# Three expert loads ahead of the load that waits for the gathers, ranking and mask from PSUM, positions from two products

## The chip, the core and the metric

The kernel runs on one core of a Trainium2 chip. The metric is the time of one execution on the device, in microseconds (us). Several executions are timed and their median is given. The engines are PE (TensorE, matrix products, with PEld for its weight loads), DVE (VectorE), ACT (ScalarE), POOL (GpSimd) and SP (SyncE). SP computes nothing here: it issues the transfers that bring weights from HBM to SBUF. Each engine runs its own program in the order in which it is written, and the engines wait for one another through semaphores.

## The reference, cut to what matters

Two blocks follow one another on 256 tokens of width 1024, all in float32. The first has a retention layer, a sparse-attention layer and two feed-forward layers. The second has a spatial gate, windowed attention, and at its end a mixture of 16 experts in which each expert chooses its tokens. The change touches only that last part:

```python
cap = max(1, CAPACITY_FACTOR * N // N_EXPERTS)          # 2 * 256 // 16 = 32
logits = jnp.einsum('bnd,de->bne', h, w_router)
aff = jax.nn.softmax(logits, axis=-1)
top_w, top_idx = lax.top_k(jnp.swapaxes(aff, 1, 2), cap)   # each expert takes its 32 best tokens
xe = jax.vmap(lambda hb, ib: hb[ib])(h, top_idx)
g = jnp.einsum('becd,edf->becf', xe, w_gate)
u = jnp.einsum('becd,edf->becf', xe, w_up)
y = jnp.einsum('becf,efd->becd', jax.nn.silu(g) * u, w_down)
```

The 16 experts have three matrices each, 1024x2048, 1024x2048 and 2048x1024, 24 MB in float32 for one expert. The result of each expert is weighted with the token's share and added to the token's row.

## The kernel before, in words

**Weights.** SP issues all weight transfers in one queue, in the order of its program (lines 474 to 588). The dense layers come first, in units of 1 MB. Then come the experts: `load_expert(g)` (line 496) issues load g, 2 MB, of which there are 12 for each expert (`E_UNITS`, 4 of gate, 4 of up, 4 of down), 192 in all. Load g goes into slot g mod 11 (`ERING` = 11, `e_slots`, line 451). The slots lie where earlier stages kept their data, so that each of the first 11 loads waits for the end of some earlier use. Slot 9 lies over the tokens, and load 9 waits for `h2lo_ev`, which POOL raises when it has made the low parts of the normalized tokens (line 2480). Slot 10 lies over those high and low parts themselves, which the gathers read: load 10 waits for `xe_mm` at 16, all gathers done. Load 10 carries the third down unit of expert 0. From load 11 on, load g waits for `e_used` at g - 10: PE has used up the unit that lay in the slot.

**Experts on PE.** `expert(e)` (line 1305) runs unit 0 to 11 of one expert: for each unit it waits until the load has landed, does 16 matmul records (eight instructions) and raises `e_used` by one. Units 0 to 7 are gate and up (line 1328), units 8 to 11 are down (line 1357). Expert 0's first product needs the gathered tokens. `gather(j)`, line 1277, picks the tokens of half of the experts for one of the 8 chunks of the width, as a product with a matrix `pick` of zeros and ones. Gathers 0 to 3 stand ahead of expert 0, gathers 4 to 7 after its unit 0, 8 to 11 after unit 2 and 12 to 15 after unit 4 (`GATHERS`, line 50).

**The router.** The shares of the 16 experts are turned by PE so that each expert has a row of 256 shares in PSUM (line 1263, `r_tr` at 1). DVE copies them to SBUF as `work` (line 2350) and finds the 32 largest of each row: four times a maximum of eight (line 2353) and a replacement of these eight by -1 (line 2354). What is below zero after that is the mask of the chosen tokens (line 2355). PE turns the mask back (line 1267), DVE copies it (line 2358), and three products give each chosen token its place in its expert's list (lines 1273 to 1275): a triangular matrix times the mask of each token half, and a matrix of ones times the first half's mask, added to the second half. From the places DVE makes `pick` (line 2374). Every step of DVE waits for the one before it (`step`, `r_seq`).

**Beside it.** ACT writes the scaled tokens and their high parts (lines 1775 and 1776), and POOL subtracts for the low parts (line 2480) at the same time as DVE ranks. After gather 15 POOL also issues a transfer of 512 KB, the final gain.

Of the kernel before, what the change touches and what calls it, by code (L numbers as in the profile page):

```python
# [9 lines left out]
ALU = mybir.AluOpType  # L10
# [5 lines left out]
T = 256  # L16
# [20 lines left out]
EXPERTS = 16  # L37
CAP = 2 * T // EXPERTS
# [8 lines left out]
ERING = 11  # L47
E_UNITS = 12
E_LOADS = E_UNITS * 16
# [67 lines left out]
LN_END = 6  # L117

R_ROOT, R_NEG, R_AFF = 1, 4, 6
R_MASK = R_AFF + 2 + 2 * (CAP // 8)  # L120
R_MASKT = R_MASK + 1

IN2_ORDER = [4, 5, 6, 7, 12, 13, 0, 1, 2, 3, 8, 9, 10, 11] + list(range(14, 22))
# [2 lines left out]
def program(nc, a, out):  # L126

    ctx = ExitStack()
    with ctx:
# [28 lines left out]
        ones = sb("ones", [P, P])  # L158
# [23 lines left out]
        ps = ctx.enter_context(nc.psum_tensor("ps", [P, 8, 512], F32))  # L182
# [18 lines left out]
        def tab(name):  # L201
            o, n = TABS[name]
            return tabs[:, o:o + n]
# [78 lines left out]
        e_small = smalls[:, 0:128].rearrange("p (a n) -> p a n", a=2)  # L282
        rank_work = sq[:, 0:2, :]
# [127 lines left out]
        r_pos = sem("router_pos")  # L411
# [63 lines left out]
        def _(sp):  # L475
# [97 lines left out]
                load_expert(g)  # L573
            sp.wait_ge(h2lo_ev, 4)
            load_expert(9)
            for g in (ERING, ERING + 1):
                sp.wait_ge(e_used, g - ERING + 1)
                load_expert(g)
            sp.wait_ge(xe_mm, 16)
            load_expert(10)  # L580
            for g in range(ERING + 2, E_LOADS):
                sp.wait_ge(e_used, g - ERING + 1)
                load_expert(g)

# [83 lines left out]
        def _(pe):  # L668
# [601 lines left out]

            pe.wait_ge(r_seq, R_MASKT)
            m = [e_small[:, 1, t * EXPERTS:(t + 1) * EXPERTS] for t in range(2)]
            pe.matmul(ps[:, 4, 0:EXPERTS], tab("tri"), m[0], start=True, stop=True)
            pe.matmul(ps[:, 4, EXPERTS:2 * EXPERTS], ones[:], m[0], start=True, stop=False)
            pe.matmul(ps[:, 4, EXPERTS:2 * EXPERTS], tab("tri"), m[1], start=False, stop=True).then_inc(r_pos, 1)

            def gather(j):

# [523 lines left out]
        def _(dve):  # L1802
# [521 lines left out]
            def step(ins):  # L2324
                seq[0] += 1
                ins.then_inc(r_seq, 1)
                dve.wait_ge(r_seq, seq[0])
# [19 lines left out]

            dve.wait_ge(r_tr, 1)
            work = rank_work[0:EXPERTS, 0, :]
            step(dve.tensor_copy(work, ps[0:EXPERTS, 5, 0:T]))  # L2350
            top = e_small[0:EXPERTS, 0, 32:40]
            for _r in range(CAP // 8):
                step(dve.max(top, work))
                step(dve.match_replace(work, top, work, -1.0))
            step(dve.tensor_scalar(rank_work[0:EXPERTS, 1, :], work, 0.0, None, ALU.is_lt))
            assert seq[0] == R_MASK
            dve.wait_ge(r_tr, 2)
            step(dve.tensor_copy(e_small[:, 1, 0:32], ps[:, 7, 0:32]))
# [240 lines left out]
```

## Time and profile before

| What | Value |
| --- | --- |
| times of three executions | 2045.26, 2047.32, 2049.45 us, median 2047.32 |
| span of the profiled execution, first to last instruction | 2045.0 us |
| PE busy | 1619.0 us (79%) |
| DVE busy | 735.9 us (36%) |
| ACT busy | 571.3 us (28%) |
| POOL busy | 134.9 us (7%) |
| read from HBM | 595.50 MB, 293 GB/s over the span |

The page gives the span of the profiled execution alone; which of the three times it belongs to is not given. All three lie above the span. The busy shares are averages over two very different parts: the dense layers, about 1120 us, in which PE is nearly always busy, and the experts, about 920 us. Times inside the span are counted from its start. In the rows, `x16` is the number of instructions in a group, `[... <-...]` the idle time of the engine before it and what ended it.

### The profile page before, as it was taken

How to read it: one execution, taken by the hardware profiler on the slowest of the kernel's cores; microseconds unless marked ns; L12 is line 12 of the kernel's file. 1: busy time of each engine (PE TensorE's matmuls, PEld its weight loads, DVE VectorE, ACT ScalarE, POOL GpSimd, SP SyncE). 2: the span in 40 equal slices, each digit the busy share in tenths (PEclk: the TensorE clock that was granted, in tenths of full speed). 3: DMA queues.
4: the chain of work that ended last, by engine and by line, in shares of the span. 5: the costliest groups of instructions: out<-in, count | busy, mean ns of one | idle time of the engine just before them, and what ended most of it. 6: DMA issues, size and time to landing. Idle time of an engine off the chain costs nothing.

```text
span 2045.0 us, 26879 instructions
## 1 busy us (share of the span) xinstructions
PE 1619.0 (79%) x11591; PEld 1110.1 (54%) x11591; DVE 735.9 (36%) x1046; ACT 571.3 (28%) x952; POOL 134.9 (7%) x127
## 2 busy tenths in 40 slices
PE   7999999989889999999998856565556566656654
PEld 7899999988468999897897311111111111111111
DVE  6556755573647755667755200000000000000000
ACT  4455544443765444445664000000000000000000
POOL 1001100000321300001300000000000000000000
PEclk9999999989999999999999977888787877877788
DMA  9545595548694655363267899999999999999997
GB/s 328 187 142 171 119 254 184 185 159 254 252 317 140 218 185 184 104 186 124 83 252 283 353 428 427 428 428 427 428 427 428 428 428 428 428 427 428 428 428 312
DMA packets 155164, 604.33 MB, mean 296 GB/s; under 512 B 6670, under 2 KB 107207, under 8 KB 127255
## 3 DMA queue, kind: packets, MB, share of 16 engines
q1 hardware_dynamic: 146224, 587.23, 73.4%
q10 hardware_dynamic: 7704, 11.24, 1.8%
q0 software_dynamic: 1136, 4.40, 1.7%
q8 instruction: 78, 1.28, 0.2%
q14 instruction: 22, 0.18, 0.0%
HBM read 595.50 MB, written 4.20 MB: 293 GB/s over the span
## 4 chain that ended last, share of the span: by engine, by line
PE 53%; DMA 34%; DVE 6%; another core or an unknown queue 4%; ACT 3%; issue 1%; SPq 0%; POOL 0%; ACTq 0%; DVEq 0%
PE ps L705 19%; PE ps L774 11%; DMA arena<-in_w_exp_gate 5%; DMA arena<-in_w_exp_down 5%; DMA dense_ring<-in_w_exp_up 5%; DMA dense_tables<-in_w_exp_down 5%; PE ps L1328 4%; PE ps L759 3%; DMA late_expert_slots<-in_w_exp_gate 2%; DMA arena<-in_w_exp_up 2%; DMA residual_normed_squares<-in_w_exp_up 2%; DMA late_expert_slots<-in_w_exp_down 2%; DMA dense_tables<-in_w_exp_up 2%; DMA dense_ring<-in_w_exp_gate 2%; PE ps L1357 2%
## 5 line engine op out<-in xcount | busy, mean ns | idle before, releaser
L705 PE MATMUL ps<-split_operands 128*128 128x256 f32 x3504 | 430.3, 284 | 6.3 <-DVE split_operands L610 3.7
L610 DVE TENSOR_TENSOR split_operands<-dense_ring,split_operands 128x1024 fp32r<-128x1024 f32 x282 | 343.5, 1260 | 241.0 <-ACT split_operands L602 240.7
L705 PEld LDWEIGHTS ps<-split_operands 128*128 128x128 f32 x3504 | 424.0, 192 | 8.1 <-DVE split_operands L610 4.3
L602 ACT ACTIVATE split_operands<-dense_ring 128x1024 fp32r<-128x1024 f32 x290 | 290.6, 1050 | 318.1 <-PE ps L705 153.0
L2402 DVE TENSOR_TENSOR arena<-arena,ps 128x512 f32<-128x512 f32 x16 | 11.0, 688 | 574.2 <-PE ps L1328 574.2
L1783 ACT ACTIVATE arena<-ps 128x512 f32<-128x512 f32 x16 | 9.6, 597 | 584.8 <-PE ps L1328 584.8
L774 PE MATMUL ps<-split_operands 128*128 128x256 f32 x1248 | 151.6, 283 | 2.7 <-DVE split_operands L620 2.7
L774 PEld LDWEIGHTS ps<-split_operands 128*128 128x128 f32 x1248 | 150.2, 192 | 4.7 <-DVE split_operands L620 3.5
L774 PE MATMUL ps<-hidden_split,split_operands 128*128 128x256 f32 x960 | 118.6, 283 | 0.8 <-DVE split_operands L610 0.8
L774 PEld LDWEIGHTS ps<-hidden_split,split_operands 128*128 128x128 f32 x960 | 116.6, 192 | 1.0 <-DVE split_operands L610 1.0
L2410 DVE TENSOR_TENSOR tabs<-ps,tabs 128x512 f32<-128x512 f32 x16 | 11.1, 692 | 270.3 <-PE ps L1357 270.3
L1787 ACT ACTIVATE tabs<-ps 128x256 f32<-128x256 f32 x16 | 6.2, 385 | 297.7 <-PE ps L1340 297.7
L1328 PE MATMUL ps<-dense_ring,arena 128*32 128x512 f32 x304 | 51.9, 816 | 41.3 <-DMA dense_ring<-in_w_exp_gate 26.3
L1328 PE MATMUL ps<-late_expert_slots,arena 128*32 128x512 f32 x304 | 50.3, 794 | 38.1 <-DMA late_expert_slots<-in_w_exp_up 24.8
L1357 PE MATMUL ps<-arena 128*32 128x512 f32 x320 | 46.1, 701 | 36.3 <-DMA arena<-in_w_exp_down 33.2
L1328 PE MATMUL ps<-arena,residual_normed_squares 128*32 128x512 f32 x288 | 47.0, 784 | 28.5 <-DMA arena<-in_w_exp_gate 18.3
L1328 PE MATMUL ps<-dense_ring,residual_normed_squares 128*32 128x512 f32 x304 | 46.7, 743 | 28.9 <-DMA dense_ring<-in_w_exp_gate 18.6
L1328 PE MATMUL ps<-arena 128*32 128x512 f32 x256 | 42.5, 797 | 33.5 <-DMA arena<-in_w_exp_gate 16.9
L759 PE MATMUL ps<-split_operands 128*128 128x512 f32 x288 | 65.7, 389 | 0.0
L1357 PE MATMUL ps<-late_expert_slots,arena 128*32 128x512 f32 x256 | 44.0, 820 | 24.4 <-DMA late_expert_slots<-in_w_exp_down 22.0
L1357 PE MATMUL ps<-dense_ring,arena 128*32 128x512 f32 x224 | 38.2, 815 | 30.4 <-DMA dense_ring<-in_w_exp_down 29.6
L2487 POOL COPY small_weights<-tabs 128x256 f32<-128x256 f32 x16 | 6.4, 402 | 823.5 <-PE ps L1340 809.1
(353 smaller groups left out, 1821.9 us busy)
## 6 DMA issues: line engine op xcount, KB each, us to landing
dense_ring<-in_ffn_w_in SPq DMA_DIRECT2D x44, 1024.0 KB, 5.2
late_expert_slots<-in_w_exp_up SPq DMA_DIRECT2D x22, 2048.0 KB, 50.2
dense_ring<-in_w_exp_gate SPq DMA_DIRECT2D x21, 2048.0 KB, 50.1
arena<-in_w_exp_gate SPq DMA_DIRECT2D x20, 2048.0 KB, 49.5
arena<-in_w_exp_down SPq DMA_DIRECT2D x20, 2048.0 KB, 50.1
dense_ring<-in_w_exp_up SPq DMA_DIRECT2D x17, 2048.0 KB, 50.1
late_expert_slots<-in_w_exp_down SPq DMA_DIRECT2D x16, 2048.0 KB, 50.1
arena<-in_w_exp_up SPq DMA_DIRECT2D x14, 2048.0 KB, 50.5
```

The costliest lines, as they stand in the source:

```text
L602: act.activation(w_hi[:, n % 2, c], ring[U % RING][:, c], ACT.Copy).then_inc(hi_ready, 1)
L610: dve.tensor_tensor(w_lo[:, n % 2, c], ring[U % RING][:, c], w_hi[:, n % 2, c], ALU.subtract).then_inc(lo_ready, 1)
L705: mm = pe.matmul(ps[:, bank, b * T:b * T + T], left, right, start=k == 0 and i == 0, stop=k == 7 and i == 2)
L759: mm = pe.matmul(ps[:, banks[t], :], x[:, 4 * half + k, t * P:t * P + P], w[:, k, :], start=half == 0 and k == 0 and i == 0, stop=half == ...
L774: mm = pe.matmul(acc_chunk(banks, b), w[:, c, b * P:b * P + P], v[:, c, :], start=first and c == 0 and i == 0 and b % 2 == 0, stop=last an ...
L1328: mm = pe.matmul(ps[32 * j:32 * j + 32, bank, :], xe(k)[:, e * CAP:(e + 1) * CAP], sl[:, c, 512 * j:512 * j + 512], start=k == 0, stop=k == 7)
L1357: mm = pe.matmul(ps[32 * g:32 * g + 32, 6, :], e_hidT[:, m * P + 32 * (w - 8):m * P + 32 * (w - 8) + 32], sl[:, m, 512 * half:512 * half + ...
L1783: act.activation(e_silu, ps[:, 4, :], ACT.Silu).then_inc(e_act, 1)
L1787: act.activation(e_pT, ps[:, 7, 0:T], ACT.Copy).then_inc(ep_ev, 1)
L2402: dve.tensor_tensor(e_hid, e_silu, ps[:, 5, :], ALU.mult).then_inc(e_hset, 1)
L2410: dve.tensor_tensor(e_y, ps[:, 6, :], g2h, ALU.mult).then_inc(ed_ev, 1)
L2487: pool.tensor_copy(pcur, p.unsqueeze(2).to_broadcast([P, 2, 4, CAP])).then_inc(cur_set, 1)
```

## The change

Three edits. SP issues loads 13, 14 and 15, which wait for `e_used` at 3, 4 and 5, before load 10 rather than after it. DVE no longer copies the turned shares: the first maximum and the first replacement read them from PSUM, the replacement writes `work`, and the mask is now the comparison of `work` with the shares in PSUM (what was replaced is smaller than its share). The positions come from two products: the triangular matrix times both masks at once, 32 columns, and the ones times the first mask, added to columns 16 to 31.

```diff
-R_MASK = R_AFF + 2 + 2 * (CAP // 8)
+R_MASK = R_AFF + 1 + 2 * (CAP // 8)
@@ SP
-            for g in (ERING, ERING + 1):
+            for g in range(ERING, ERING + 5):
                 sp.wait_ge(e_used, g - ERING + 1)
                 load_expert(g)
             sp.wait_ge(xe_mm, 16)
             load_expert(10)
-            for g in range(ERING + 2, E_LOADS):
+            for g in range(ERING + 5, E_LOADS):
@@ PE
-            pe.matmul(ps[:, 4, 0:EXPERTS], tab("tri"), m[0], start=True, stop=True)
-            pe.matmul(ps[:, 4, EXPERTS:2 * EXPERTS], ones[:], m[0], start=True, stop=False)
-            pe.matmul(ps[:, 4, EXPERTS:2 * EXPERTS], tab("tri"), m[1], start=False, stop=True).then_inc(r_pos, 1)
+            pe.matmul(ps[:, 4, 0:2 * EXPERTS], tab("tri"), e_small[:, 1, 0:2 * EXPERTS], start=True, stop=False,
+                      skip_group_check=True)
+            pe.matmul(ps[:, 4, EXPERTS:2 * EXPERTS], ones[:], m[0], start=False, stop=True,
+                      skip_group_check=True).then_inc(r_pos, 1)
@@ DVE
-            step(dve.tensor_copy(work, ps[0:EXPERTS, 5, 0:T]))
+            shares = ps[0:EXPERTS, 5, 0:T]
             top = e_small[0:EXPERTS, 0, 32:40]
             for _r in range(CAP // 8):
-                step(dve.max(top, work))
-                step(dve.match_replace(work, top, work, -1.0))
-            step(dve.tensor_scalar(rank_work[0:EXPERTS, 1, :], work, 0.0, None, ALU.is_lt))
+                left = work if _r else shares
+                step(dve.max(top, left))
+                step(dve.match_replace(work, top, left, -1.0))
+            step(dve.tensor_tensor(rank_work[0:EXPERTS, 1, :], work, shares, ALU.is_lt))
```

SP's queue at the place of the first edit, as the difference of the two programs. The rows are loads 11 and 12, then 13 to 15 (added above, taken away below), load 10 between them, and loads 16 to 19. A row names the tensor that holds the slot and the semaphore that the load waits for; `expert_used` is `e_used`.

```order
 L506 DMA arena<-in_w_exp_down 128x4096 [waits expert_used]
 L506 DMA dense_tables<-in_w_exp_gate 128x4096 [waits expert_used]
+L506 DMA arena<-in_w_exp_gate 128x4096 [waits expert_used]
+L506 DMA dense_ring<-in_w_exp_gate 128x4096 [waits expert_used]
+L506 DMA arena<-in_w_exp_gate 128x4096 [waits expert_used]
 L506 DMA late_expert_slots<-in_w_exp_down 128x4096 [waits xe_mm]
-L506 DMA arena<-in_w_exp_gate 128x4096 [waits expert_used]
-L506 DMA dense_ring<-in_w_exp_gate 128x4096 [waits expert_used]
-L506 DMA arena<-in_w_exp_gate 128x4096 [waits expert_used]
 L506 DMA dense_ring<-in_w_exp_up 128x4096 [waits expert_used] x2
 L506 DMA late_expert_slots<-in_w_exp_up 128x4096 [waits expert_used] x2
```

Load 10 has moved behind three loads that wait only for PE's units.

DVE in the ranking, before. `small_weights` holds the eight maxima, `residual_normed_squares` the tensor `work` and the mask.

```order
L2350 COPY residual_normed_squares<-ps 16x256 [waits router_tr,router_seq]
L2353 MAX small_weights<-residual_normed_squares 16x8 [waits router_seq]
L2354 MATCH_REPLACE residual_normed_squares<-small_weights,residual_normed_squares 16x256 [waits router_seq]
...
L2355 TENSOR_SCALAR residual_normed_squares<-residual_normed_squares 16x256 [waits router_seq]
L2358 COPY small_weights<-ps 128x32 [waits router_tr,router_seq]
```

The copy is the first of ten steps between the turned shares and the turned mask. And now, DVE at the same place:

```order
L2355 MAX small_weights<-ps 16x8 [waits router_tr,router_seq]
L2356 MATCH_REPLACE residual_normed_squares<-small_weights,ps 16x256 [waits router_seq]
...
L2357 TENSOR_TENSOR residual_normed_squares<-residual_normed_squares,ps 16x256 [waits router_seq]
L2360 COPY small_weights<-ps 128x32 [waits router_tr,router_seq]
```

The copy is gone, and the mask is another instruction with a PSUM operand.

## Rows read from the trace of the kernel before

**Rows 1.** Page, part 2: busy tenths of the DMA engines, 40 slices of 51.1 us

```profile
DMA  9545595548694655363267899999999999999997
```

**Rows 2.** Windows of the stream: PE, PEld, DVE, ACT, POOL busy, clock, DMA share, GB/s

```profile
1200.00:1600.00 400.00, 235.58 (x1396) 51.27 (x1396) 13.12 (x19) 6.49 (x13) 2.42 (x6) 0.81 1.01 428
1600.00:2000.00 400.00, 241.39 (x1410) 52.88 (x1402) 14.50 (x21) 6.88 (x14) 2.82 (x7) 0.80 1.01 428
```

**Rows 3.** Timeline of SP's queue (start us, us, line): loads 9, 11, 12 and 10

```profile
1118.66 0.33 SPq L506 DMA_DIRECT2D residual_normed_squares<-in_w_exp_down  x1
1128.72 0.33 SPq L506 DMA_DIRECT2D arena<-in_w_exp_down  x1
1132.69 0.33 SPq L506 DMA_DIRECT2D dense_tables<-in_w_exp_gate  x1
1142.19 0.33 SPq L506 DMA_DIRECT2D late_expert_slots<-in_w_exp_down  x1
```

**Rows 4.** Windows around the first units of expert 0, columns as in rows 2

```profile
1125.00:1131.00 6.00, 6.00 (x41) 3.34 (x43) 2.36 (x6) 0.00 (x0) 0.00 (x0) 0.77 0.28 68
1135.00:1140.00 5.00, 5.00 (x46) 2.23 (x44) 1.95 (x4) 0.60 (x1) 0.00 (x0) 1.00 0.97 393
1140.00:1145.00 5.00, 5.00 (x48) 2.90 (x48) 1.95 (x4) 0.00 (x0) 0.57 (x1) 1.00 0.52 147
```

**Rows 5.** Timeline of DVE and POOL during the ranking

```profile
1113.51 0.41 DVE L2350 COPY residual_normed_squares<-ps 16x256 f32<-16x256 f32 x1 [0.55 <-PE ps L1263]
1113.70 4.93 POOL L2480 TENSOR_TENSOR split_operands<-residual_normed_squares,split_operands 128x512 fp32r<-128x512 f32 x4 [83.72 <-ACT split_operands L1776]
1113.95 0.42 DVE L2353 MAX8 small_weights<-residual_normed_squares 16x8 f32<-16x256 f32 x1
1117.79 0.98 DVE L2355 TENSOR_SCALAR residual_normed_squares<-residual_normed_squares 16x256 f32<-16x256 f32 x1
```

**Rows 6.** Chain of waits at the positions (start us, us): first two products

```profile
1119.58 0.61 PE ps L1273 x2
1120.18 0.43 PE ps L1274 x2
```

**Rows 7.** Groups of DVE instructions by line and shape: busy us, mean ns | idle

```profile
L2402 DVE TENSOR_TENSOR arena<-arena,ps 128x512 f32<-128x512 f32 x16 | 11.0, 688 | 574.2 <-PE ps L1328 574.2
L1826 DVE TENSOR_TENSOR residual_normed_squares<-residual_normed_squares 128x512 f32<-128x512 f32 x12 | 8.3, 692 | 4.6 <-ACT residual_normed_squares L1490 3.9
L1912 DVE TENSOR_TENSOR arena<-ps,tabs 128x256 f32<-128x256 f32 x8 | 3.3, 414 | 0.0
L2132 DVE TENSOR_SCALAR residual_normed_squares<-residual_normed_squares,mod 128x256 f32<-128x256 f32 x8 | 2.6, 346 | 0.0
```

**Rows 8.** Timeline of PE: gathers (L1287), units 0, 2, 4 and 10 of expert 0

```profile
1122.11 3.78 PE L1287 MATMUL ps<-hidden_split,split_operands 128*128 128x256 f32 x16 [1.07 <-DVE hidden_split L2374]
1125.82 2.83 PE L1328 MATMUL ps<-arena,residual_normed_squares 128*32 128x512 f32 x16
1128.58 2.19 PE L1287 MATMUL ps<-hidden_split,split_operands 128*128 128x256 f32 x16
1132.44 1.90 PE L1328 MATMUL ps<-arena 128*32 128x512 f32 x16
1138.14 1.90 PE L1328 MATMUL ps<-arena,residual_normed_squares 128*32 128x512 f32 x16
1153.34 1.90 PE L1357 MATMUL ps<-late_expert_slots,arena 128*32 128x512 f32 x16
```

**Rows 9.** Windows where the granted clock fell and rose, columns as in rows 2

```profile
1117.00:1118.00 1.00, 0.00 (x0) 0.00 (x0) 0.93 (x4) 0.98 (x2) 1.00 (x2) 0.73 0.95 410
1127.00:1128.00 1.00, 1.00 (x8) 0.20 (x4) 0.00 (x0) 0.00 (x0) 0.00 (x0) 0.65 0.00 0
```

**Rows 10.** Timeline of PE: last two units of the last expert

```profile
2028.73 3.61 PE L1357 MATMUL ps<-dense_ring,arena 128*32 128x512 f32 x16 [2.81 <-DMA dense_ring<-in_w_exp_down]
2033.61 1.92 PE L1357 MATMUL ps<-arena 128*32 128x512 f32 x16 [1.28 <-DMA arena<-in_w_exp_down]
```

## The prediction

> **What bounds the kernel now.** I read the page's slices first [rows 1]: from slice 23 on, about 1180 us, the DMA engines are busy nine tenths or more to the last slice. Two windows of 400 us each confirm it [rows 2]: 428 GB/s, while PE is busy 59 and 60 per cent. The experts' weights, 192 loads of 2048 KB, are read once each, 4.9 us of transfer apiece (2.097 MB by 428 GB/s). So from the moment at which this stream no longer breaks, the end is fixed by bytes. What matters lies before it: when the stream starts, and each opening in it. The windows just ahead [rows 4] show two openings. From 1125 to 1131 us only 68 GB/s move, so 6 x (1 - 68/428) = 5.0 us of transfer are lost; from 1140 to 1145 us 147 GB/s, so 5 x (1 - 147/428) = 3.3 us are lost (by the DMA share, 0.52, it would be 2.4 us). Between them, 1135 to 1140 us, 393 GB/s: 0.4 us.
>
> SP's queue says why [rows 3]. Load 9 is issued at 1118.66 us. Load 11 needs the slot of load 0, and goes at 1128.72, when PE has done the first unit of expert 0. Load 12 goes at 1132.69 after the second unit. Then SP stands before load 10, whose slot holds the operands of the gathers, until 1142.19; loads 13, 14 and 15, whose slots had been free from about 1134.3, 1138.2 and 1140.0 us (the ends of units 2, 3 and 4 [rows 8]), stand behind it. Load 11 flows from about 1130.3 us, 1.6 us after its issue, and 11 and 12 are through at about 1140.1: the second opening is the wait for load 10 seen from the DMA's side. The first opening is the chain that leads to unit 0: ranking on DVE, the mask, its transposes, the positions, the picks, gathers 0 to 3, unit 0. It bounds because load 11 has nothing else to wait for.
>
> **Part 1, three loads ahead of load 10.** With no other edit, 13 goes at 1134.3, 14 at 1138.2, 15 at 1140.0 and 10 at 1142.2. Loads 11 and 12 keep the engines busy until 1140.1, 5.8 us after load 13's issue, against the 1.6 us that an issue needs to flow; load 14 is 6.8 us ahead of its turn. The second opening closes: **-3.3 us**, at least -2.4 (the share), at most -3.7 (with the 0.4 us beside it). What is moved later is load 10, now sixth in the stream after 11 to 15. Its transfer is through six times 4.9 us after 1130.3, or 1159.7, plus 1.2 us for the 512 KB of the final gain, which POOL issues at the same time: about 1161 us. PE wants it for unit 10 at 1153.34 [rows 8], so PE stands there some 7.5 us where it did not. Behind that wait nothing runs dry: loads 16 to 20 need only units 5 to 9, which precede unit 10, so five loads, 24.5 us of transfer, are queued when PE stops; load 21, which needs unit 10, is due in the stream near 1185 us. PE needs 1.9 us a unit, 3.6 at the lower clock [rows 8, 10], against the stream's 4.9, and catches up within an expert. Price on the end: nothing, covered by that queue; without the cover every us of PE's wait would count.
>
> **Part 2, ranking from PSUM.** The copy of the 16x256 shares leaves: 0.41 us of DVE, 1113.51 to 1113.95 with its handover [rows 5], so -0.44. The first maximum and the first replacement now read PSUM. MAX8 reads SBUF in 0.42 us [rows 5]. No row has it on PSUM; the nearest pair is a 128x512 TENSOR_TENSOR, 692 ns from SBUF and 688 with a PSUM operand [rows 7], so I take 0 for the two, with 0.13 us at most. The Trainium skill ("VectorE: DVE Perf Modes", section "The TRN2 errata") gives a PSUM read 62 cycles more of fixed cost than an SBUF read; by that the two reads would give back an estimated 0.13 us. The 692 and 688 ns speak against it.
>
> The mask: TENSOR_SCALAR on 16x256 took 0.98 us, from 1117.79 to 1118.77, though a TENSOR_SCALAR of 256 elements elsewhere takes 346 ns [rows 5, 7]. POOL's four subtractions end at 1118.63, 0.14 us ahead of it. I read that as DVE standing behind POOL for a shared way into SBUF. MAX8, which reads one operand from SBUF, ran at its 0.42 us beside the same POOL work. The Trainium skill ("SBUF — State Buffer", "Who interferes with whom") has VectorE share a port pair with GpSimd in its two-port modes, and leaves an instruction with one SBUF input outside them free; by that rule the new mask does not wait. The new mask is a TENSOR_TENSOR with one operand in PSUM; 128x256 of that form takes 414 ns [rows 7]. That is **-0.57 us**. The other end is a mask that still ends with POOL: 0. I take -0.57, since the new form is that of the row.
>
> **Part 3, two products.** Three products follow one another, 0.61, 0.43 and about 0.43 us on the chain [rows 6]; they are weight loads of 128x128, with 16 columns behind each. One goes: -0.43. The first now streams 32 columns in place of 16, twice; the lower bound for that is 0, the upper 0.1 us; I take 0.03, so **-0.40**. The step that prepares the offsets on DVE (0.18 us) stays beside the products, 1.0 us instead of 1.5: covered.
>
> **Sum.** Parts 2 and 3 bring unit 0 forward by 0.44 + 0.57 + 0.40 = 1.4 us. Load 9 is not moved (it waits for POOL's last subtraction), so the first opening shrinks from 5.0 to 3.6 us, and everything of part 1 is 1.4 us earlier with the same margins. Nothing else on the chain is late: POOL's low parts, which the gathers also need, are there at 1118.63, two us before the gathers' new start near 1120.7. Together -3.3 - 1.4 = **-4.7 us**. Against the profiled span of 2045.0 us that is 2040.3. The three times have a median of 2047.32, 2.3 us above that span, some of it around the span and some the spread of 4.2 us between them; I take the difference over to the median: **2042.6 us**, 0.23 per cent less.
>
> **The clock.** PE's granted clock is at its lower level, 1.2 of 2.4 GHz, while the first gathers and most of unit 0 run: the first sixteen products take 3.78 us, the later sixteens 2.19, and unit 0 2.83, later units 1.90 [rows 8]. It fell between 1117 and 1118 us, while PE stood idle, and rose between 1127 and 1128 us, with PE busy [rows 9]. If it rises with the work, 1.4 us earlier, my sum stands. If it rises at the old moment, 1.4 us more of work run at half speed and 0.7 us are given back. If it rises soon after the gathers begin, up to 3.78 - 2.19 + 2.83 - 1.90 = 2.5 us are won on top.
>
> **Rivals.**
> 1. The loads work, the mask still ends with POOL. For it: the old mask did. Against it: MAX8 with its one SBUF input did not wait. Gain 3.3 + 0.4 = 3.7 us: 2043.6. Chance 0.14.
> 2. The clock comes back sooner: up to 2.5 us more, 2040.1 to 2042. For it: less idle time ahead of the gathers. Against it: PE still stands idle for most of 4.4 us. Chance 0.14.
> 3. The tail or the early gathers fall at the lower clock: the last unit took 1.92 us in this trace, the same work 3.61 one step before [rows 10]; +1.7 us gives 2044.3, and with the 0.7 us above 2045.0. Chance 0.17.
> 4. The second opening stays, and the three loads do not do what they say: load 13 would have to be issued after 1138.5, 1.6 us before load 12 is through, so unit 2 would have to end 4.2 us later than it did. Nothing in the trace delays it; unit 2 follows unit 1 on PE without a gather between them. Gain 1.4 us: 2045.9. Chance 0.04.
> 5. Slower, by load 10's place. If queued transfers share the engines instead of going in turn, load 10 lands with loads 16 to 20, near 1185 us; PE ends unit 10 at 1187, load 21 flows 1.6 us after that, and the stream loses about 4 to 6 us, against 4.7 won: up to 2048.6, and 2052 if further units then follow at the lower clock's 3.6 us. It decides as soon as PE waits for load 10 longer than the 24.5 us queued behind. Against it: in the tail, where PE waits for each load, units start 4.88 us apart, one load after the other [rows 10]. Chance 0.05.
>
> **How the numbers follow.** The forecast, 2041.5 to 2043.6 around 2042.6, has the remaining 0.46. A difference of about 0.2 per cent, 4.1 us, is what a measurement of this kernel can tell from no change, so the limit lies at 2043.2, only 0.6 us above my number. Faster: three quarters of the forecast's own 0.46, all of rival 2, and a third of rivals 1 and 3: 0.35 + 0.14 + 0.10 = 0.59. Slower by over 4.1 us: a part of rival 5 and the spread of the times: 0.03. Same: 0.38. The range takes in rival 2 at its best and rival 3 with rival 1's loss, and the 2 us by which the old times spread to either side of their median: 2039.8 to 2046.3.
>
> **What would show it.** Load 13's issue before 1134 us and load 10's near 1141. No 5 us window under 400 GB/s from the start of load 11 on. A wait of PE ahead of expert 0's unit 10, for load 10, of 6 to 9 us, with the stream unbroken beside it. The mask at about 0.41 us; the first MAX8 and replacement at 0.42 to 0.48. Two products in about 1.05 us. Unit 0 finished 1.4 us earlier, counted from the transposes of the shares. The prediction is wrong if 428 GB/s is not kept through expert 0, if the mask ends with POOL, or if the span moves by less than the two openings do.

## The result, and the profile after

Over 20 executions of each kernel the changed one has a median of **2046.44 us** and the kernel before 2051.15 us. The ratio is **0.9977**, with a 95% interval of 0.9967 to 0.9988: 4.7 us less, between 2.5 and 6.8. The forecast difference was 4.7 us. The forecast time, 2042.6 us, was not reached: 2046.44 lies 0.14 us above the upper end of the range, 2046.3. The difference came out as forecast, and to the tenth of a us that is luck, since the interval is 4.3 us wide; the level from which it was taken did not. The kernel before had shown 2047.32 us as the median of three executions and has 2051.15 over twenty, which lie between 2045.26 and 2060.43. The three known times are among these twenty: the lowest, the sixth and the eighth from below.

The profiled execution of the changed kernel took 2047.58 us, with a span of 2045.8 us, so 1.8 us lie around the span. Set beside the 2045.0 us of before, the span has grown by 0.8 us. The two traces therefore have to be taken apart before they say anything on the change. I cut both at three marks: the start of the turning of the shares (L1263), the start of gather 4, which is the end of unit 0, and the start of PE's last unit.

| Stretch | before | after | difference |
| --- | --- | --- | --- |
| start to the turning of the shares (dense part) | 1113.01 | 1117.02 | +4.01 |
| turning to the end of unit 0 | 15.57 | 13.17 | -2.40 |
| end of unit 0 to PE's last unit (the stream) | 905.03 | 901.46 | -3.57 |
| PE's last unit to the end (the tail) | 11.39 | 14.15 | +2.76 |
| span | 2045.0 | 2045.8 | +0.8 |

The change touches only the second and third stretch, which are 5.97 us shorter together. The first and the last differ although their code is the same.

The page of the changed kernel, part 2, the row that answers to [rows 1]:

```profile
DMA  9545595548684655363366999999999999999996
```

Its timeline of SP's queue, the answer to [rows 3], with load 9, 11, 12, then the three moved loads, then load 10:

```profile
1122.67 0.33 SPq L506 DMA_DIRECT2D residual_normed_squares<-in_w_exp_down  x1
1130.32 0.33 SPq L506 DMA_DIRECT2D arena<-in_w_exp_down  x1
1134.29 0.33 SPq L506 DMA_DIRECT2D dense_tables<-in_w_exp_gate  x1
1136.01 0.33 SPq L506 DMA_DIRECT2D arena<-in_w_exp_gate  x1
1139.99 0.33 SPq L506 DMA_DIRECT2D dense_ring<-in_w_exp_gate  x1
1141.70 0.33 SPq L506 DMA_DIRECT2D arena<-in_w_exp_gate  x1
1143.80 0.33 SPq L506 DMA_DIRECT2D late_expert_slots<-in_w_exp_down  x1
```

Load 13 goes 1.7 us after load 12, where SP had stood 9.5 us before load 10. Windows of the changed kernel, columns as in [rows 2], the answer to [rows 4]:

```profile
1127.00:1133.00 6.00, 6.00 (x47) 3.86 (x50) 3.33 (x8) 0.00 (x0) 0.00 (x0) 0.90 0.68 238
1133.00:1148.00 15.00, 15.00 (x132) 6.90 (x128) 5.45 (x10) 0.60 (x1) 0.96 (x2) 1.00 1.00 425
1148.00:1163.00 15.00, 5.78 (x50) 1.82 (x42) 1.38 (x2) 0.39 (x1) 0.40 (x1) 0.86 1.01 425
```

The first opening now loses 6 x (1 - 238/428) = 2.7 us, where it lost 5.0 (both windows lie around the issue of load 11). After it the stream is whole: 425 GB/s over the 30 us in which the second opening lay. Timeline of DVE and POOL in the changed kernel, the answer to [rows 5]; POOL's row ends at 1122.63:

```profile
1117.52 0.42 DVE L2355 MAX8 small_weights<-ps 16x8 f32<-16x256 f32 x1 [0.55 <-PE ps L1263]
1117.71 4.92 POOL L2482 TENSOR_TENSOR split_operands<-residual_normed_squares,split_operands 128x512 fp32r<-128x512 f32 x4 [83.73 <-ACT split_operands L1777]
1118.05 0.40 DVE L2356 MATCH_REPLACE8 residual_normed_squares<-small_weights,ps 16x256 f32<-16x256 f32 x1
1118.48 0.42 DVE L2355 MAX8 small_weights<-residual_normed_squares 16x8 f32<-16x256 f32 x1
1121.36 0.41 DVE L2357 TENSOR_TENSOR residual_normed_squares<-residual_normed_squares,ps 16x256 f32<-16x256 f32 x1
```

The maximum takes 0.42 us from PSUM and 0.42 from SBUF, and the mask is over at 1121.77, 0.86 us before POOL is. The chain of waits at the positions, the answer to [rows 6], and PE's timeline, the answer to [rows 8]: gathers 0 to 3, unit 0, the next gathers, and unit 10 behind its wait.

```profile
1122.56 0.64 PE ps L1273 x2
1123.20 0.41 PE ps L1275 x2
```

```profile
1124.68 3.73 PE L1288 MATMUL ps<-hidden_split,split_operands 128*128 128x256 f32 x16 [1.07 <-DVE hidden_split L2376]
1128.33 1.92 PE L1329 MATMUL ps<-arena,residual_normed_squares 128*32 128x512 f32 x16
1130.19 2.19 PE L1288 MATMUL ps<-hidden_split,split_operands 128*128 128x256 f32 x16
...
1164.92 1.08 PE L1358 MATMUL ps<-late_expert_slots,arena 128*32 128x512 f32 x4 [9.79 <-DMA late_expert_slots<-in_w_exp_down]
```

The gathers ran at the lower clock as before, but unit 0 did not: 1.92 us in place of 2.83. And the tail, the answer to [rows 10], with the last eight products behind it, which took 1.99 us in the trace of before:

```profile
2026.77 3.64 PE L1358 MATMUL ps<-dense_ring,arena 128*32 128x512 f32 x16 [3.81 <-DMA dense_ring<-in_w_exp_down]
2031.65 3.64 PE L1358 MATMUL ps<-arena 128*32 128x512 f32 x16 [1.24 <-DMA arena<-in_w_exp_down]
...
2036.11 3.68 PE L1299 MATMUL ps<-tabs 64*128 64x512 f32 x8 [0.81 <-DVE tabs L2412]
```

### The profile page after: what moved, and what is told of

Same layout as the page of the kernel before. It is cut to its first block, busy times and chain, and to the rows that moved or that the text cites. A ratio compares the mean times of both kernels' runs of the same rounds, so it can differ in the third digit from the quotient of the medians.

```text
span 2045.8 us, 26874 instructions
## 1 busy us (share of the span) xinstructions
PE 1621.9 (79%) x11589; PEld 1113.9 (54%) x11589; DVE 735.3 (36%) x1045; ACT 571.7 (28%) x952; POOL 134.9 (7%) x127
## 4 chain that ended last, share of the span: by engine, by line
PE 53%; DMA 34%; DVE 6%; another core or an unknown queue 3%; ACT 3%; issue 1%; ACTq 0%; DVEq 0%
PE ps L705 19%; PE ps L774 11%; DMA dense_ring<-in_w_exp_gate 7%; DMA arena<-in_w_exp_down 5%; DMA late_expert_slots<-in_w_exp_up 5%; PE ps L1329 5%; DMA late_expert_slots<-in_w_exp_down 3%; PE ps L759 3%; DMA dense_ring<-in_w_exp_down 2%; DMA late_expert_slots<-in_w_exp_gate 2%; DMA arena<-in_w_exp_gate 2%; DMA dense_tables<-in_w_exp_gate 2%; DMA dense_ring<-in_w_exp_up 2%; DMA residual_normed_squares<-in_w_exp_gate 2%; PE ps L1150 2%
## 5 line engine op out<-in xcount | busy, mean ns | idle before, releaser
L1358 PE MATMUL ps<-arena 128*32 128x512 f32 x320 | 54.9, 819 | 35.1 <-DMA arena<-in_w_exp_down 33.5
L1329 PE MATMUL ps<-dense_ring,arena 128*32 128x512 f32 x304 | 51.8, 815 | 33.3 <-DMA dense_ring<-in_w_exp_gate 20.3
L1329 PE MATMUL ps<-late_expert_slots,residual_normed_squares 128*32 128x512 f32 x256 | 39.3, 742 | 31.7 <-DMA late_expert_slots<-in_w_exp_up 19.3
L1329 PE MATMUL ps<-arena 128*32 128x512 f32 x256 | 40.6, 766 | 28.7 <-DMA arena<-in_w_exp_gate 16.7
L1329 PE MATMUL ps<-arena,residual_normed_squares 128*32 128x512 f32 x288 | 40.2, 681 | 25.8 <-DMA arena<-in_w_exp_gate 16.4
```

Source lines behind the costliest of these rows:

```text
L1329: mm = pe.matmul(ps[32 * j:32 * j + 32, bank, :], xe(k)[:, e * CAP:(e + 1) * CAP], sl[:, c, 512 * j:512 * j + 512], start=k == 0, stop=k == 7)
L1358: mm = pe.matmul(ps[32 * g:32 * g + 32, 6, :], e_hidT[:, m * P + 32 * (w - 8):m * P + 32 * (w - 8) + 32], sl[:, m, 512 * half:512 * half + ...
```

## The experiments

Theory: the time is that of the turning of the shares, plus the chain to unit 0, plus a stream of fixed bytes and its openings, plus the tail. Rivals: the parts of the change overlap; the late load 10 costs something; the difference lies in the clock alone. All traces are cut at the same marks, because the dense part moves the whole span by up to 9 us between executions. Ratios are to the kernel before, timed in the same set: its median was 2046.44 us beside the loads alone and the ranking alone, 2050.85 beside the four kernels from load 10 after 20 to both, and 2050.19 beside the last three. So medians of different sets are not to be compared with one another; the ratios are, and they can differ by 0.0006 from the quotient of two medians.

| Kernel | turning | to end of unit 0 | stream | tail | median us | ratio (95%) |
| --- | --- | --- | --- | --- | --- | --- |
| before | 1113.01 | 15.57 | 905.03 | 11.39 | 2051.15 | |
| changed | 1117.02 | 13.17 | 901.46 | 14.15 | 2046.44 | 0.9977 (0.9967 to 0.9988) |
| loads alone | 1113.89 | 15.58 | 901.07 | 14.16 | 2043.01 | 0.9988 (0.9976 to 1.0) |
| ranking and products alone | 1117.79 | 13.12 | 904.97 | 13.32 | 2047.57 | 1.0001 (0.9991 to 1.0012) |
| mask against zero | 1115.66 | 15.34 | 901.25 | 11.35 | one execution | |
| mask, two SBUF operands | 1112.83 | 15.14 | 901.38 | 11.35 | one execution | |
| load 10 after 20 | 1122.20 | 13.34 | 907.20 | 14.26 | 2053.2 | 1.0008 (0.9993 to 1.0024) |
| busy in the ranking | 1120.46 | 12.59 | 901.34 | 11.41 | 2045.83 | 0.9972 (0.9956 to 0.9989) |
| busy in the tail | 1117.74 | 12.99 | 901.18 | 11.39 | 2045.28 | 0.997 (0.9953 to 0.9988) |
| both | 1117.39 | 12.55 | 901.97 | 11.39 | 2046.5 | 0.9973 (0.9955 to 0.9991) |
| busy at the norms | 1112.08 | 13.36 | 901.32 | 11.34 | 2041.21 | 0.9957 (0.994 to 0.9973) |
| busy at all | 1114.37 | 12.59 | 901.29 | 11.35 | 2040.9 | 0.9949 (0.9933 to 0.9965) |
| changed, once more | 1113.56 | 12.96 | 901.18 | 14.10 | 2044.56 | 0.9967 (0.9954 to 0.998) |

### The loads alone

```diff
-            for g in (ERING, ERING + 1):
+            for g in range(ERING, ERING + 5):
@@
-            for g in range(ERING + 2, E_LOADS):
+            for g in range(ERING + 5, E_LOADS):
```

> Only the order of the loads is changed: 13, 14 and 15 ahead of load 10; ranking, mask and products are those of before. Theory (the stream's openings add up): the second opening (147 GB/s in the trace of before) is gone, the first stays at about 5.0 us; the stretch from the turning of the shares to the start of PE's last unit is 3.3 to 3.7 us shorter than the 920.6 us of before, or about 917; unit 0 ends 15.6 us after the turning, as before, give or take the clock. Time 3.3 us (0.16%) below before. PE stands 7 to 10 us ahead of unit 10. Rival (the gain of the whole change came from the ranking and the clock): 920.6 us as before, ratio 1.000.

The stream takes 901.07 us, 3.96 less than before, and unit 0 ends at 15.58, as before. Together the turning to PE's last unit takes 916.65 us, where about 917 was expected. PE waits 9.78 us ahead of unit 10, within the 7 to 10 expected. The time is 0.12% lower, and the interval reaches 1.0, so the time alone would not have shown it. Windows of this kernel: the first opening is there, 6 x (1 - 126/428) = 4.2 us in this window, the second is not.

```profile
1127.00:1133.00 6.00, 6.00 (x48) 2.89 (x44) 3.06 (x7) 0.00 (x0) 0.00 (x0) 0.87 0.43 126
1133.00:1148.00 15.00, 15.00 (x136) 6.81 (x128) 4.74 (x9) 0.60 (x1) 0.96 (x2) 1.00 0.99 420
```

### Ranking, mask and products alone

```diff
-            for g in range(ERING, ERING + 5):
+            for g in (ERING, ERING + 1):
@@
-            for g in range(ERING + 5, E_LOADS):
+            for g in range(ERING + 2, E_LOADS):
```

(The difference is to the changed kernel.)

> Ranking and mask from PSUM and two products, with the loads in the order of before. Theory: mask in 0.41 us, unit 0 ends 14.2 us after the turning of the shares (15.6 less 1.4), 13.2 if the clock rises early; the second opening stays at about 3.3 us of lost transfer; from the turning to PE's last unit 919.2 us, or 918.2 with the early clock. Time 1.4 us (0.07%) below before, which the times cannot tell from no change. Rival (the two parts overlap, so that either alone gives most of the gain): 916 us or less here and in the run with the loads alone.

Unit 0 ends at 13.12 us, the early-clock case, and the stream takes 904.97 us, as before. The two parts overlap little if at all: 2.45 and 3.96 us alone are 6.41, and together they give 5.97 in the first trace of the changed kernel and 6.46 in the second, further down. The time does not show this part: it is level with before, 1.0001, and 2.45 us would be a ratio of 0.9988, just below the interval. This trace is the one with the longest dense part so far, but that does not explain a median of eleven. The gain of this part is therefore shown in the stretch and not in the time. Its second opening is the old one, with the 147 GB/s of before:

```profile
1143.00:1148.00 5.00, 5.00 (x49) 2.48 (x51) 1.96 (x4) 0.00 (x0) 0.57 (x1) 1.00 0.52 147
```

### What the mask waited for

Two kernels, one execution each. In the first the mask is again the comparison with zero:

```diff
-            step(dve.tensor_tensor(rank_work[0:EXPERTS, 1, :], work, shares, ALU.is_lt))
+            step(dve.tensor_scalar(rank_work[0:EXPERTS, 1, :], work, 0.0, None, ALU.is_lt))
```

> The changed kernel with one instruction put back: the mask is the TENSOR_SCALAR that compares work with zero, both in SBUF. It starts 0.44 us earlier against POOL's four subtractions than it did before the change. Theory (DVE stood behind POOL): it ends within 0.15 us of the end of POOL's last subtraction again, so it lasts 0.44 us longer than the 0.98 us of before, about 1.4 us. Rival (the instruction is slow by itself): 0.98 us again. Second rival (nothing but chance): about 0.35 us, as the same form took elsewhere.

In the second the shares are copied to SBUF, and the mask reads both operands there:

```diff
-            shares = ps[0:EXPERTS, 5, 0:T]
+            shares = sq[0:EXPERTS, 4, :]
+            step(dve.tensor_copy(shares, ps[0:EXPERTS, 5, 0:T]))
```

> The changed kernel with the shares copied to SBUF first (0.44 us more on the chain), and the mask a TENSOR_TENSOR of two SBUF operands instead of one in SBUF and one in PSUM. It starts where the mask of before started, while POOL still subtracts. Theory A (what counts is the number of operands in SBUF): it stands behind POOL as the old mask did and takes 0.8 to 1.0 us. Theory B (only TENSOR_SCALAR stands behind POOL): 0.41 us. The first maximum and replacement read SBUF here and PSUM in the changed kernel: 0.42 and 0.40 us in both if the place of the operand costs nothing.

The mask in the first and in the second, from their timelines of DVE:

```profile
1120.00 1.42 DVE L2357 TENSOR_SCALAR residual_normed_squares<-residual_normed_squares 16x256 f32<-16x256 f32 x1
1117.61 1.12 DVE L2358 TENSOR_TENSOR residual_normed_squares<-residual_normed_squares 16x256 f32<-16x256 f32 x1
```

Counted from the turning of the shares, POOL's subtractions end at 5.60 to 5.63 us in all four traces. The mask against zero starts at 4.34 and takes **1.42 us**, to 5.76; in the kernel before it started at 4.78 and took 0.98, to 5.76 as well. It ends with POOL wherever it starts. With two SBUF operands it takes 1.12 us, to 5.90, where 0.8 to 1.0 us was expected. With one operand in PSUM it takes 0.41. So the instruction was not slow by itself, and TENSOR_SCALAR is not the only one that waits: a TENSOR_TENSOR with two SBUF operands stood behind POOL as well, and the same TENSOR_TENSOR with one of them in PSUM did not, nor did MAX8 or the replacement. By the rule of the Trainium skill ("SBUF — State Buffer", "Who interferes with whom"), two SBUF inputs contend with a GpSimd instruction that reads SBUF; the trace agrees, with 1.12 against 0.41 us.

The two traces also say how the savings depend on one another. With the mask against zero the copy is gone and the positions come from two products, yet the gathers start only 0.44 us sooner than before (8.66 us after the turning, before 9.10), and unit 0 ends at 15.34, 0.23 sooner. What the copy's removal saves is lost again in the wait for POOL, and the clock rose no sooner than before. So of the 2.40 us by which unit 0 ends sooner in the changed kernel, all but 0.23 hang on the one edit of the mask, in one execution.

### Load 10 without loads queued behind it

```diff
-            for g in range(ERING, ERING + 5):
+            for g in range(ERING, ERING + 10):
@@
-            for g in range(ERING + 5, E_LOADS):
+            for g in range(ERING + 10, E_LOADS):
```

> The changed kernel with load 10 moved further back, behind loads 11 to 20 instead of 11 to 15. Load 21 needs unit 10, and unit 10 needs load 10, so no load at all is queued behind it. Theory (what made the wait for load 10 free was the five loads queued behind it): the stream runs dry from the end of load 10's transfer until load 21 flows, 2.4 us of landing, 1.7 us of unit 10 and 1.6 us until it flows, 5.7 us; PE waits ahead of unit 10 for some 35 us; PE's last unit starts 907 us after the end of unit 0 instead of the 901.1 to 901.5 of the kernels with load 10 after 15; time 0.25 to 0.3% above the changed kernel, so level with or 0.05% above the kernel before. Rival (the place of load 10 does not matter, the stream refills): 901.3 us, 0.2% below before.

The stream takes 907.20 us, 5.74 more than in the changed kernel, where 5.7 was expected, and the ratio is 0.3% above the changed kernel's, as expected. Timeline of PE and SP, and windows, of this kernel:

```profile
1194.58 3.64 PE L1358 MATMUL ps<-late_expert_slots,arena 128*32 128x512 f32 x16 [34.09 <-DMA late_expert_slots<-in_w_exp_down]
1200.32 0.33 SPq L506 DMA_DIRECT2D arena<-in_w_exp_down  x1
```

```profile
1190.00:1195.00 5.00, 0.42 (x4) 0.20 (x8) 0.00 (x0) 0.00 (x0) 0.00 (x0) 0.50 0.55 233
1195.00:1200.00 5.00, 5.00 (x32) 1.13 (x28) 0.00 (x0) 0.00 (x0) 0.00 (x0) 0.63 0.30 56
```

PE waits 34.1 us; as long as loads are queued that costs nothing, and the price begins when they are through. The two windows lose 2.3 and 4.3 us of transfer. The sum that gave 5.7 was right in its total and not in its terms: unit 10 took 3.64 us, at the lower clock, where 1.7 was put in, and PE started 1.1 to 1.6 us after the last bytes, which moved between 1193.0 and 1193.5 us, where 2.4 was put in. The next load's transfer began 0.7 to 1.0 us after its issue at 1198.28 us, where 1.6 was put in. In the changed kernel PE waits 9.8 us for the same load with five loads behind it, and loses none.

### PE kept busy in the ranking, in the tail, in both

```diff
             mm.then_inc(r_tr, 1)
+            for _ in range(6):
+                pe.matmul(ps[:, 6, 0:384], tab("tri"), tabs[:, 0:384], start=True, stop=True)
```

> The changed kernel with six products of 128x384 columns (result unused, into PSUM bank 6, which nobody reads there) on PE behind the turning of the shares, where PE stands idle for 4.4 us while DVE ranks. They are 0.64 us each at the upper level of the clock, 3.8 us in all. Theory (the clock had fallen because PE stood idle; the gathers then run at half speed): the clock stays at its upper level, gathers 0 to 3 take 2.2 us instead of 3.7, the two products 0.2 to 0.4 us less, unit 0 ends 11.2 to 11.5 us after the turning instead of 13.2 to 15.6, PE's last unit starts 912.5 to 913 us after it; time 0.3% below before. Rival (the products only delay PE, or the clock falls all the same): unit 0 ends at 13.2 us or later, time as for the changed kernel, 0.2% below before.

```diff
+            def keep_busy(e, w):
+                if e == EXPERTS - 1 and w < 11:
+                    for _ in range(3):
+                        pe.matmul(ps[:, 7, 0:384], tab("tri"), tabs[:, 0:384], start=True, stop=True)
@@ behind each unit's e_used
+                        keep_busy(e, w)
```

> The changed kernel with three such products behind each of units 0 to 10 of the last expert, into PSUM bank 7 while it is free. Theory (part of the spread between executions is the clock's level in the tail): the last unit takes 1.92 us and the last eight products 1.99 us, the tail from the start of the last unit to the end is 11.4 us in every trace, where it was 14.15 us in the changed kernel's trace and between 11.35 and 14.16 us in others; time 1.3 us (0.06%) below the changed kernel in the median. Rival (PE, at the lower level, can no longer keep up with the stream when it does 1.9 to 3.8 us more a unit): the last unit starts late, tail 14 us or more, time above the changed kernel's.

> Both sets of added products. Theory: the two add up, from the turning of the shares to the end 924 us, where the changed kernel's trace has 928.8 and that of before 932.0; time 0.35% below before. Rival (one undoes the other, as with a clock that falls later when PE was kept busy): no better than the better of the two alone.

In the ranking the products did less than half of what was expected. The clock stayed up through the positions (`pick` starts 6.39 us after the turning, 6.91 in the changed kernel), but then it fell after all, at about 1128.2 us or 7.7 us after the turning, in the middle of the gathers, which took 3.35 us. Unit 0 ends at 12.59 us, and at 12.55 and 12.59 in the two other traces with these products. That is 0.6 better than in the changed kernel's trace, not 1.7 to 2, and 0.4 to 0.8 better than in the six traces that have the edits without these products (12.96 to 13.36). In the tail they did what was expected: the last unit 1.92 us, the last eight products 1.99, tail 11.39. Both sets together did not add up: from the turning to the end 925.9 us, where 924 was expected and where the two alone have 925.3 and 925.6. Without the products in the last expert the tail was 11.34 to 11.41 us in five traces as well and 13.3 to 14.3 in five, so in the median little more than 1 us can be won, and the ratios of all three, 0.997 to 0.9973, cannot be told from the changed kernel's 0.9977 and 0.9967.

### PE kept busy at the norms, and the changed kernel again

What was still open was the cause of the miss: why one execution's dense part is longer than another's. Within the dense part I summed the time at the lower level of the clock over windows of 1 us. It goes with the turning of the shares (the last three rows are kernels that follow below):

| Trace | us at the lower level | turning starts at |
| --- | --- | --- |
| before | 24 | 1113.0 |
| mask, two SBUF operands | 27 | 1112.8 |
| loads alone | 27 | 1113.9 |
| mask against zero | 31 | 1115.7 |
| both | 31 | 1117.4 |
| busy in the tail | 34 | 1117.7 |
| changed | 38 | 1117.0 |
| ranking alone | 41 | 1117.8 |
| busy in the ranking | 48 | 1120.5 |
| load 10 after 20 | 48 | 1122.2 |
| changed, once more | 27 | 1113.6 |
| busy at the norms | 14 | 1112.1 |
| busy at all | 17 | 1114.4 |

Windows of the trace with two SBUF operands, and then of the one with load 10 after 20: in the second the clock is down in both stretches of the attention, and in the first it isn't.

```profile
470.00:500.00 30.00, 26.25 (x224) 24.02 (x223) 15.44 (x21) 14.20 (x23) 0.00 (x0) 1.00 0.92 307
540.00:560.00 20.00, 18.61 (x162) 10.57 (x164) 15.67 (x56) 16.34 (x67) 10.11 (x18) 1.00 0.64 233
```

```profile
470.00:500.00 30.00, 24.99 (x188) 22.05 (x188) 13.83 (x19) 12.89 (x23) 0.00 (x0) 0.89 0.86 287
540.00:560.00 20.00, 17.22 (x130) 9.86 (x126) 12.16 (x46) 13.20 (x56) 7.21 (x12) 0.83 0.51 187
```

The experiment adds products at three places where the clock fell in every trace, around the two bias tables and ahead of the second feed-forward layer:

```diff
+            def filler(bank, n):
+                for _ in range(n):
+                    pe.matmul(ps[:, bank, 0:384], tab("tri"), tabs[:, 0:384], start=True, stop=True)
@@ bias_table
+                    if i % 5 == 4 and i < 14:
+                        filler(1, 1)
                 mm.then_inc(brow_mm, 1)
+                filler(1, 3 if half == 0 else 5)
@@ ahead of ffn(1, ...)
+            filler(5, 5)
```

> The changed kernel with added 128x384 products on PE (results unused) at three places of the dense part where its clock fell in every trace so far while PE did small products or nothing: around the two bias tables (near 222 and 424 us, five and seven products) and ahead of the second feed-forward layer (near 631 us, five). Question: what makes one execution's dense part longer than another's. In the ten traces so far the time at the lower level within it, summed over windows of 1 us, goes from 24 to 48 us and the turning of the shares starts at 1113 to 1122 us, about 0.4 us later for each us. Theory (the clock's falls set the length of the dense part): the falls at 224, 428 and 634 us are gone or shorter, 15 to 25 us less at the lower level, and the turning starts at 1103 to 1112 us; time 0.2 to 0.5% below the changed kernel's. Rival (the falls are a mark of waits that cost the time by themselves): the turning starts at 1113 to 1122 us as before, or later by the added products.

> The products of the run before and those behind the turning of the shares and in the last expert together. Theory: the gains add up: turning at 1103 to 1112 us, from there to the end 925 to 926 us, as in the earlier run with both of those, time 0.3 to 0.7% below the changed kernel's and 0.5 to 0.9% below the kernel before. Rival (a fall that is prevented at one place comes at the next): no better than the run before.

> The changed kernel itself once more, beside the kernel before and the two others on one chip. Theory: 4.7 us below the kernel before, ratio 0.9977, from the end of unit 0 to PE's last unit 901.1 to 901.5 us, whatever the level of both kernels' times in this set. The level itself: the kernel before had medians of 2051.15, 2046.44 and 2050.85 us in three sets, so 2042 to 2047 us here. Rival (the gain depends on the chip): a ratio outside 0.9967 to 0.9988.

With the products at the norms the time at the lower level is 14 us, 10 less than in the best trace before, and the median is 2041.21 us, beside 2044.56 for the changed kernel in the same set: ratios 0.9957 and 0.9967. That is 0.16% less, where 0.2 to 0.5% was expected, and the two intervals overlap widely. With all products it is 17 us at the lower level, 2040.9 us and **0.9949**, the lowest of all, 3.7 us or 0.18% below the changed kernel, where 0.3 to 0.7% was expected. The intervals of 0.9949 and 0.9967 overlap a little, so this is likely and not shown, and 0.9949 and 0.9957 cannot be told apart. The expected start of the turning, 1103 to 1112 us, was missed: 1112.1 and 1114.4. The added products take time themselves where the clock falls in spite of them (in the first of the two traces the ten records behind the second bias table took 5.0 us, those ahead of the second layer 3.4), and a fall near 541 us came in both traces. A straight line through the eleven traces without products at the norms has 0.34 us for each us at the lower level, and would put these two at 1109.5 and 1110.6 us. They lie 2.6 and 3.7 us above it. So the table shows that the clock's falls go with the length of the dense part; that they cause it, or all of its spread, is not shown, and the rival, falls that mark waits which cost the time by themselves, is not excluded.

The changed kernel once more has 0.9967, the lower end of its first interval, and 901.18 us of stream. From the turning to PE's last unit it takes 914.14 us, 6.46 less than the 920.60 of before.

## Why the prediction was right in its difference and missed the time

**The level, the step that failed.** The prediction took its difference over to the median of three times, 2047.32, and gave the spread 2 us to either side. The kernel before has medians of 2051.15, 2046.44, 2050.85 and 2050.19 us in four sets, single times from 2044 to 2060. The term that was mis-sized is this spread: not 2 us but some 8 us to either side for one execution, and 2.4 us for a median (2046.44 to 2051.15). The traces say where it lies: up to 9.4 us in the dense part (1112.8 to 1122.2) and up to 2.9 in the tail (11.34 to 14.26), both with PE's clock down in one execution and up in another. The three times with 4.2 us between them were read as the spread instead of as a small sample of it. Part of the level may go with the chip, which no experiment separates: the median of 2046.44 is of one chip, and 2050.85 and 2050.19 are both of another. With 2051.15 as its base the same difference would have given 2046.4, the measured time. The range's lower end does not follow from its own terms either: rival 2 at its best, 2040.1, less the 2 us would be 2038.1 and not 2039.8.

**Part 1, the loads.** Right in kind, and a little small: -3.3 us, at most -3.7, was forecast; the stream is 3.57 and 3.85 us shorter in the two traces of the changed kernel, and 3.96 with the loads alone. The other cause of that opening, a late slot, was not there: load 13 goes 1.7 us after load 12.

**Load 10's late place.** The price on the end, nothing, was right, and the experiment with load 10 after 20 shows that the queue behind it is the reason. The wait itself was mis-sized: 7.5 us forecast, 6 to 9 given as the sign, 9.8 measured. The sum ended with load 10's transfer and had no term between that and PE's start. In the trace with load 10 after 20 PE starts 1.1 to 1.6 us after the last bytes, so such a term is half of the 2.3 us or somewhat more; the rest is open.

**Part 2, ranking and mask.** Right term by term: 0 for the PSUM reads (0.42 and 0.40 us), -0.57 for the mask (0.41 us), -0.44 for the copy. From the turned shares to the end of the mask the chain is 1.01 us shorter, 4.75 after 5.76. The terms of the copy and the mask are not independent, though: with a mask that waits for POOL the copy's 0.44 us would have been worth nothing. The reason given for the old mask's 0.98 us was an inference from one row; the two executions with other masks bear it out, as the mask against zero began 0.44 us sooner and ended at the same 5.76 us. The estimated 0.13 us for the two PSUM reads, after the Trainium skill ("VectorE: DVE Perf Modes", "The TRN2 errata"), is not what they took.

**Part 3.** Forecast -0.40; the two products take 1.05 us on the chain, the three took 1.46, and the picks start 6.91 us after the turning in place of 8.35, 1.44 less for parts 2 and 3 together, where 1.41 was summed.

**The clock.** The sum let the clock rise with the work, 1.4 us earlier. It rose about 3.5 us earlier, counted from the turning: at 14.7 us before, at 11.2 in the changed kernel, where the granted clock is 0.50 from 1127 to 1128 us and 0.90 in the next us. So unit 0 took 1.92 us and not 2.83, and ended 2.40 us sooner, not 1.4. This was rival 2 in part. Why the clock rose sooner is not shown; its fall came at the same place, 4.4 us after the turning before and 4.3 in the changed kernel. The shorter unit 0 is no chance of one trace: in the six traces that have the edits and no products added in the ranking (changed, ranking alone, load 10 after 20, tail, norms, once more) unit 0 ends at 12.96 to 13.36 us, in the two without the edits at 15.57 and 15.58, and in the two where the mask still waits for POOL at 15.34 and 15.14. So the sum of the two touched stretches is nearer to -6.0 us than to -4.7, and that the first timed difference was 4.7 us is luck. The timed differences, 4.7 us and, once more, 0.33% or 6.8 us, hold both numbers within their intervals.

**The tail.** Rival 3 took place in this trace, and was mis-sized: +1.7 us for the last unit, but the eight products behind it slowed too, from 1.99 to 3.68, and the tail grew by 2.76. It says nothing on the change, since the kernel with the loads alone has it and the two with other masks have not.

**The other rivals.** The mask did not end with POOL (rival 1); its price was right, as the trace with the mask against zero starts the gathers 0.44 us sooner and not 1.4. The second opening did not stay (rival 4). Rival 5 had the right place and the right point: it decides where PE's wait outlasts the queue. But its condition, transfers that share the engines, did not hold.

**The signs.** One sign of being wrong did appear: the span should have shrunk by what the two openings did, and it grew by 0.8 us, though both openings shrank. The untouched stretches moved it, so the sign was badly chosen; the stretch from the turning to PE's last unit would have been the right one.

## What to carry to other kernels

In a stage that streams weights, look for openings in the stream and not for busy engines: a load that waits for something late holds up all that stand behind it in its queue, and moving it back cost nothing here as long as enough loads that don't depend on it were queued behind it (five were enough for a wait of 9.8 us, none cost 5.7 us); count them. Cut two traces at marks that both kernels share and compare stretch by stretch, since here the untouched parts moved by 4 and 2.8 us while the change was worth 6. Before a time is forecast, and not only a difference, ask how far one execution lies from the next, and give a base from three executions that width.

## What the runs showed of the hardware that I had not expected

- A TENSOR_TENSOR on DVE with both operands in SBUF took 1.12 us beside POOL's subtractions, and 0.41 us with one operand in PSUM; the copy to SBUF ahead of it costs 0.44 us on top. Leaving the data in PSUM was the faster form twice. That the mask's operand lay in PSUM decided more than its own 0.57 us, since a mask that waits for POOL takes back what the copy's removal saves.
- A step 1.4 us sooner on the chain gave 2.4 us, as unit 0 then ran at 2.4 GHz in place of mostly 1.2. Why the clock rose so much sooner is open.
- Six unused products in PE's idle time moved the clock's fall from between 1.4 and 4.4 us after the turning of the shares, where PE stood idle, to between 7.3 and 7.7 us after it, into the gathers, and did not prevent it.
- The same program spends between 24 and 48 us of its dense part at the lower clock, and takes 1113 to 1122 us for it.
